# Gate-up matrices of a mixture of experts streamed in 4 MB transfers, with normed rows stored in the gather's order

**Profiler page.** The page is one execution under the profiler, slowest core; times in us unless marked ns, Lnnn a source line. Parts: engine busy times, 40 slices in busy tenths (PEclk is TensorE's granted clock), DMA queues, the critical chain, the costliest instruction groups (busy, mean ns, idle before and its releaser), DMA issues.

```text
span 1225.8 us, 14701 instructions
## 1 busy us (share of the span) xinstructions
PE 1182.8 (96%) x5911; PEld 623.8 (51%) x5911; DVE 296.7 (24%) x674; ACT 143.1 (12%) x284; POOL 46.2 (4%) x82
## 2 busy tenths in 40 slices
PE   8999999999999999999989999999998999989996
PEld 7888678877443444444343434343443434433432
DVE  4343311223123122121213131313121222212222
ACT  2122111002001101000101010010100000000012
POOL 3032310000000000000000000000000000000000
PEclk9999999999999999999989999999999999999999
DMA  9652775474999999999999999999999999999995
GB/s 323 234 206 97 245 258 208 138 274 167 409 389 422 427 427 428 429 429 428 429 429 430 429 428 428 428 428 427 428 428 428 429 429 428 428 428 428 428 418 217
DMA packets 65902, 450.85 MB, mean 368 GB/s; under 512 B 4449, under 2 KB 35469, under 8 KB 40768
## 3 DMA queue, kind: packets, MB, share of 16 engines
q1 hardware_dynamic: 62432, 438.95, 86.8%
q0 software_dynamic: 3088, 10.77, 2.7%
q10 hardware_dynamic: 344, 0.61, 0.1%
HBM read 444.46 MB, written 6.08 MB: 368 GB/s over the span
## 4 chain that ended last, share of the span: by engine, by line
PE 73%; DMA 24%; DVE 2%; ACT 0%; issue 0%; POOL 0%; DVEq 0%; SPq 0%; POOLq 0%
DMA ring<-in_w_down 24%; PE psum L957 21%; PE psum L968 19%; PE psum L890 19%; PE psum L1040 5%; PE psum L1028 2%; PE psum L1069 1%; PE psum L1070 1%; PE psum L1057 0%; PE psum L756 0%; PE psum L771 0%; PE psum L913 0%; PE psum L958 0%; DVE normed L1832 0%; PE psum L744 0%
## 5 line engine op out<-in xcount | busy, mean ns | idle before, releaser
L957 PE MATMUL psum<-ring,x_T 128*64 128x512 f32 x768 | 350.3, 599 | 0.8 <-DMA ring<-in_w_gate_up 0.4
L958 PE MATMUL psum<-ring,x_T 128*64 128x512 f32 x768 | 350.4, 599 | 0.0
L968 PE MATMUL psum<-ring,act_T 128*64 128x512 f32 x736 | 174.6, 629 | 25.4 <-DMA ring<-in_w_down 25.4
L957 PEld LDWEIGHTS psum<-ring,x_T 128*64 128x64 f32 x768 | 99.4, 137 | 191.1 <-issue 180.6
L890 PE MATMUL psum<-u_T,ring 128*128 128x264 f32 (+1 forms) x576 | 136.2, 391 | 0.0
L1755 DVE TENSOR_TENSOR hg<-psum,params 128x512 f32<-128x512 f32 x32 | 22.1, 692 | 436.7 <-PE psum L1028 436.7
L1040 PEld LDWEIGHTS psum<-one_hot,normed 128*128 128x128 f32 x816 | 101.0, 196 | 39.2 <-issue 38.3
L968 PEld LDWEIGHTS psum<-ring,act_T 128*64 128x64 f32 x736 | 56.7, 144 | 126.2 <-issue 124.7
L890 PEld LDWEIGHTS psum<-u_T,ring 128*128 128x128 f32 x576 | 107.2, 190 | 22.4 <-issue 3.5
L957 PE MATMUL psum<-late_ring,x_T 128*64 128x512 f32 x256 | 118.2, 600 | 0.0
L958 PE MATMUL psum<-late_ring,x_T 128*64 128x512 f32 x256 | 118.2, 600 | 0.0
(11 more groups left out here) (272 smaller groups left out, 871.8 us busy)
## 6 DMA issues: line engine op xcount, KB each, us to landing
ring<-in_w_gate_up SPq DMA_DIRECT2D x96, 2048.0 KB, 27.4
ring<-in_w_down SPq DMA_DIRECT2D x42, 2048.0 KB, 31.4
late_ring<-in_w_gate_up SPq DMA_DIRECT2D x32, 2048.0 KB, 28.8
late_ring<-in_w_down SPq DMA_DIRECT2D x14, 2048.0 KB, 31.5
ring<-in_w_in SPq DMA_DIRECT2D x21, 1024.0 KB, 5.3
ring<-in_w_down SPq DMA_DIRECT2D x12, 1024.0 KB, 26.9
ring<-in_state_ret POOLq DMA_DIRECT2D x8, 512.0 KB, 6.9
out<-ring POOLq DMA_DIRECT2D x8, 512.0 KB, 4.5
```

The lines of the kernel that those rows point to most:

```text
L957: mm(psum[0:CAP, 2 * j + n], x, gate, start=first, stop=final)
L958: last = mm(psum[CAP:P, 2 * j + n], x, up, start=first, stop=final)
L968: last = mm(psum[j * CAP:(j + 1) * CAP, 4 + n], hidden[:, j, 4 * h + i], w, start=h == 0 and i == 0, stop=h == 1 and i == 3)
```

**Starting point.**

| what | before |
|---|---|
| median of three runs | 1227.98 us |
| profiled execution, time / span | 1227.6 us / 1225.8 us |
| PE (TensorE matmul) busy | 1182.8 us, 96% |
| mean granted TensorE clock | 0.984 |
| DMA, whole span | 450.85 MB, 368 GB/s |
| DMA in the first of 40 slices | 323 GB/s at a busy share of 9 tenths |
| DMA from 500 to 600 us | 428 GB/s at a share of 1.01 |
| chain that ended last | PE 73%, DMA 24%, DVE 2% |
| `w_in` load (mixer, rows of 1 KB) | x21, 1024.0 KB each, 5.3 us to landing |
| gate-up load into `ring` | x96, 2048.0 KB each, 27.4 us to landing |
| down load into `ring` | x42, 2048.0 KB each, 31.4 us to landing |

**Task.**

```python
def moe(x, w_router, b_router, w_gate_up, b_gate_up, w_down, b_down):
    ...
    top_val, top_idx = lax.top_k(logits, TOP_K)
    gates = jax.nn.softmax(top_val, axis=-1)
    ...
    def expert_block(args):
        tok, e = args
        xb = x_pad[tok]
        h = jnp.einsum('rd,df->rf', xb, w_gate_up[e]) + b_gate_up[e]
        gate = jnp.minimum(h[:, :D_FF], SWIGLU_LIMIT)
        up = jnp.clip(h[:, D_FF:], -SWIGLU_LIMIT, SWIGLU_LIMIT)
        glu = gate * jax.nn.sigmoid(gate * SWIGLU_ALPHA)
        return jnp.einsum('rf,fd->rd', (up + 1.0) * glu, w_down[e]) + b_down[e]
    ...
    y = jnp.zeros((NT, D), y_sorted.dtype).at[order // TOP_K].add(y_sorted * g_sorted[:, None])
```

**Patch.** From the second body on, the four gate-up chunks of an expert are loaded as two transfers of 4 MB into two neighbouring slots, with 32 KB contiguous in HBM for a partition. Such a load waits until both slots are free, and TensorE waits for both halves at once, on a semaphore of the pair of slots. HEAD, LAST and the first body still load in halves of 2 MB, 16 KB a partition; all down loads are as they were. A partition now holds four neighbouring channels of a pair of chunks (512q + 4p + i), so ScalarE's copy writes `normed` in that order, the gather reads it contiguously, and the weights of the norm are laid out alike.

```diff
-        gu_w = ins["w_gate_up"].rearrange("l e (k p i) f -> (l e) p k (i f)", p=P, i=2)
+        gu_w = ins["w_gate_up"].rearrange("l e (k p i) f -> (l e) p k (i f)", p=P, i=4)
...
+        def gate_up_rows(e, k):
+            return gu_w[bass.ds(e, 1), :, k // 2, k % 2 * SLOT:(k % 2 + 1) * SLOT].rearrange("a p f -> p (a f)")
+
+        def load_pair(sp, p, c, b):
+
+            j, _, k = BODY[c]
+            s = chunk_slot(BODY, c, b)
+            src = gu_w[bass.ds(2 * p + j, 1), :, k // 2, :].rearrange("a p f -> p (a f)")
+            sp.dma_start(slots_of_pair(s), src).then_inc(pair_in[s // 2], 16)
...
+                    if chunks is BODY and chunks[c][1] == "gu":
+
+                        if chunks[c][2] % 2 == 0:
+                            sp.wait_ge(used, chunk_number(r, chunks, p, c + 1) - RING + 1)
+                            load_pair(sp, p, c, b)
+                        continue
                     sp.wait_ge(used, chunk_number(r, chunks, p, c) - RING + 1)
                     load_chunk(sp, chunks, p, c, b)
 
-            with sp.Fori(1, NPAIR - 1, 2) as p:
+            def stream_first_body():
+
+                for c in range(len(BODY)):
+                    sp.wait_ge(used, chunk_number(0, BODY, 1, c) - RING + 1)
+                    j, part, k = BODY[c]
+                    if part == "dn":
+                        load_chunk(sp, BODY, 1, c)
+                    else:
+                        s = chunk_slot(BODY, c)
+                        sp.dma_start(slot(s), gate_up_rows(2 + j, k)).then_inc(
+                            second_half_in[KC // 2 * j + k // 2] if k % 2 else pair_in[s // 2], 16)
+
+            stream_first_body()
+            stream(0, BODY, 2, 1)
+            with sp.Fori(3, NPAIR - 1, 2) as p:
                 for b in range(2):
                     stream(0, BODY, p + b, b)
...
-            pool.dma_start(ffn_pairs.rearrange("p (k i) -> p k i", i=2),
-                           ins["norm_ffn"].rearrange("l (k p i) -> p (l k) i", p=P, i=2)).then_inc(ffn_in, 16)
+            pool.dma_start(ffn_pairs.rearrange("p (k i) -> p k i", i=4),
+                           ins["norm_ffn"].rearrange("l (k p i) -> p (l k) i", p=P, i=4)).then_inc(ffn_in, 16)
...
-                    pe.wait_ge(expert_in[s], chunk_there(r, chunks, p, c, b))
+                    if chunks is not BODY:
+                        pe.wait_ge(expert_in[s], chunk_there(r, chunks, p, c, b))
+                    elif k % 2 == 0:
+                        pe.wait_ge(pair_in[s // 2], pair_there(r, p, c, b))
+                    elif b == 0:
+                        pe.wait_ge(second_half_in[KC // 2 * j + k // 2], 16)
...
-                    d0 = k // 2 * 2 * P + k % 2
                     for t in range(3):
                         last = mm(psum[:, bank + half, (k % 4) * P:(k % 4 + 1) * P],
-                                  normed[:, t, d0:d0 - k % 2 + 2 * P:2],
+                                  normed[:, t, k * P:(k + 1) * P],
                                   one_hot[:, t].rearrange("p j c -> p (j c)"), start=t == 0, stop=t == 2)
...
-                A(normed[0:n, t], banks((4, 6, 0)[t], 2)[0:n], ACT.Copy, scale=rstd[0:n, t:t + 1]).then_inc(xn_ready, 1)
+                A(normed[0:n, t].rearrange("p (k i c) -> p k i c", k=2, i=4),
+                  banks((4, 6, 0)[t], 2)[0:n].rearrange("p (k c i) -> p k i c", k=2, i=4), ACT.Copy,
+                  scale=rstd[0:n, t:t + 1]).then_inc(xn_ready, 1)
```

More of the change, by code:

```diff
@@ L382, in build @@
         expert_in = [sem(f"expert_in{s}") for s in range(RING)]
+        pair_in = [sem(f"pair_in{q}") for q in range(RING // 2)]
+        second_half_in = [sem(f"second_half_in{i}") for i in range(4)]
         stored, y_out = sem("stored"), sem("y_out")
@@ L465, in chunk_number, with pair_there, slots_of_pair @@
             return PASS * r + len(BODY) * (p - 1) + len(HEAD) + c
+        TWO_BODIES = (NPAIR - 2) // 2
         def chunk_there(r, chunks, p, c, b=0):
-            before = c if chunks is HEAD else len(HEAD) + b * len(BODY) + c
-            whole = 16 * (PASS // RING) * r + 16 * (before // RING + 1)
+            before = 16 * (1 + TWO_BODIES + 2) * r
             if chunks is HEAD:
-                return whole
-            return whole + 16 * len(BODY) // RING * (p - b - 1)
+                return before + 16
+            if chunks is LAST:
+                return before + 16 * (1 + TWO_BODIES + 1 + c // RING)
+            return before + 32 + 8 * (p - b - 1)
+        def pair_there(r, p, c, b):
+            return 16 * 2 * TWO_BODIES * r + 16 * (1 + BODY[c][0]) + 16 * (p - b - 1)
+        def slots_of_pair(s):
+            return ring[:, s * SLOT:(s + 2) * SLOT] if s < RING_EARLY else late_ring[:, (s - RING_EARLY) * SLOT:(s - RING_EARLY + 2) * SLOT]
+        def gate_up_rows(e, k):
[5 more added lines that the diff above has]
+            sp.dma_start(slots_of_pair(s), src).then_inc(pair_in[s // 2], 16)
         def load_chunk(sp, chunks, p, c, b=0):
@@ L480, in load_chunk @@
                 e = 2 * (0 if chunks is HEAD else p) + j
-                src = gu_w[bass.ds(e, 1), :, k, :].rearrange("a p f -> p (a f)")
-                sp.dma_start(slot(s), src).then_inc(expert_in[s], 16)
+                sp.dma_start(slot(s), gate_up_rows(e, k)).then_inc(expert_in[s], 16)
                 return
```

**Predicted.** The prediction took the DMA engines to bound the expert stage at about 429 GB/s. From 1228 us it took off 4.3 us for fewer packets and added 1 us of idle queue, giving 1224.5 us, range 1217 to 1231 us.

**Effect.** New time over old: 0.9959, so close to no change.

The changed kernel takes 1221.54 us (median of five runs, 1220.86 to 1221.64); the kernel before, beside it, 1227.27 us (1226.23 to 1229.21). The ratio is 0.9959, 95% interval 0.9948 to 0.9970: faster by 0.41%, some 5 us. The profiled execution took 1221.64 us, with a span of 1219.9 us.

What follows compares the result with a forecast made beforehand.

Steps and rivals of the forecast that it cites:

- What bounds the kernel, and the main cause: Expert stage: the DMA engines bound it at about 429 GB/s, 58.7 us a body; packets twice as long save about 4.3 us.
- a fixed 10 ns a packet: Weight stream: estimated fixed time per packet, from a straight line through 48 ns at 1 KB and 611 ns at 16 KB.
- The gather and the reordered copy lie beside the stream: Gather and copy of the normed rows: they read and write as much as before, so they don't move the end.
- One us of idle queue at the second body: Load queue, second body: pairs waiting for two free slots leave a lead of a chunk or less; 1 us allowed.
- the 5.2 us forecast: Second expert of a body: its pairs' loads start one gate-up chunk later, 5.2 us.
- The waits only move: TensorE, expert stage: it also waits at the second expert's first pair, but its spare 4.5 us a body only move there.
- The way to a slower kernel: Second body: both delayed pairs find an empty queue, longer packets bring nothing; up to 8 us idle, 1236 us; slower had 0.18.

**Why the prediction was right, and where it missed.**

It forecast 1224.5 us in a range of 1217 to 1231, 3.5 us faster, and faster by over 0.2% as the likeliest outcome. Measured were 1221.54 us beside 1227.27 us, 0.41% less.

**What bounds the kernel, and the main cause: right.** The kernel became faster because its stream of weights, which bounds the expert stage, goes in packets of 32 KB instead of two of 16 KB, and each packet carries a fixed cost. That is what the prediction said. In the traces a packet of 1 KB takes a median of 46 ns, one of 16 KB 613 to 614 ns and one of 32 KB 1216 ns: merging two saves 10 to 12 ns. A body (the work on one pair of experts) merges 32 pairs of packets on each engine, and the bodies came 58.44 us apart for 58.74. Over the 13 bodies that have the long packets, 0.30 us each is 3.9 us, where 4.3 us had been forecast from a fixed 10 ns a packet. What shows the cause is the kernel that kept the 4 MB transfers, the waits and the gather and put packets of 16 KB back: 0.9992 of the time before, bodies 58.7 us apart, where the full change has 0.9959 and 58.4. The difference of the two ratios, 0.0033, is 4.0 us. Larger transfers gave nothing: two transfers of 2 MB for each one of 4 MB, also with packets of 16 KB, came to the same 0.9992. One reading was too smooth: about 429 GB/s was said of every slice from the eleventh on, but the first three of them moved 409, 389 and 422 GB/s. The stream is steady only from the fourteenth.

The Trainium skill, DMA: Bandwidth & Descriptors, section Why small descriptors are slow (HBM only), names a fixed overhead of about 3 cycles per packet. At the 850 MHz which the same page of the Trainium skill has for the fabric, that is an estimate of 3.5 ns. The 10 to 12 ns measured here are more, and the measurement decides; they hold at 16 KB too, where the overhead is under 2% of a packet. By the section Where 436 GB/s comes from of the same page of the Trainium skill the ports end at 435.2 GB/s; the stream after moved 429 to 432 GB/s over stretches of 100 us, which agrees with it as a ceiling of the average and would leave little more to be had this way. Single slices of the profile reach 437 GB/s. The same section of the Trainium skill lets the HBM side, about 358 GB/s, bind such loads; the 431 GB/s measured here lie above that.

**The gather and the reordered copy lie beside the stream: right for the time, wrong in its reason.** The reason given was that both read and write as much as before. But the order counts: a gather's matmul shortened from 281 to 275 ns, a body whose weights are there takes 53.9 us for 54.2, and from the first gather to the first down pair it takes 62.45 us for 63.28, 0.8 us less. This gain is lost again in the wait for the stream: with the order alone changed in the kernel before, it took 934.0 us from the first gather to the end for 934.1, and the ratio of the times was 0.9997 (0.9988 to 1.0006). What the reordered copy prevents was not seen at all. Without it the new layout of the channels would be gathered at a stride of 16 bytes, and that kernel takes 1281.7 us, 4.55% more than before, with TensorE on 97% of the chain that ended last.

**One us of idle queue at the second body: this term was not there.** The prediction added 1 us because a pair of chunks is issued only when both of its slots are free. The pairs of the second expert are indeed issued later, 4.5 us against the rest of the body (first at 394.70 us in the trace after; 392.60 before, less the 2.4 us by which all of the body is early), close to the 5.2 us forecast. But the queue still had work. From 350 to 430 us it ran clearly short in one window only, with a DMA share of 0.81 after and 0.80 before. With packets of 16 KB the kernel took 1224.65 us when it waited for both slots and 1224.58 us with each half issued and waited for on its own.

**The waits only move: right.** The time for which TensorE waits for the stream, some 4 us a body, went from a down pair (4.03 us) to three gate-up pairs (1.99, 1.20 and 0.96 us), and the time between bodies stayed that of the stream. The way to a slower kernel, 1236 us by an emptied queue and no gain from longer packets, happened in neither half.

**The sum.** As written, 1228 - 4.3 + 1 is 1224.7 us and not 1224.5; the forecast does not hang on this. Without the 1 us of idle queue it would have been 1223.7 us, 4.3 us faster. The packets give 3.9 us by the bodies. In the profiled executions it takes 929.8 us from the first gather to the end after the change, for 933.8 us with 4 MB transfers of 16 KB packets and 934.1 us before. The ratio says 5.0 us (3.7 to 6.4). The 4 us of the packets lie within that interval; whether some 1 us more comes from elsewhere stays open. With halves of 16 KB packets issued and waited for on their own, the ratio was 0.9986 (0.9978 to 0.9995), a small gain without longer packets that no trace explains. The two profiles differ by 5.9 us, of which about 1.6 us is a later first gather in the execution of before, after a stretch at a lower granted clock (0.91 and 0.88). With the order alone changed in the kernel before it started at 290.40 us instead of 291.69, so this most likely belongs to that one execution.

**What to carry to other kernels.**

Where the DMA share is 1.00 and TensorE waits for weights, longer rows can give only the fixed time of the packets that they save. Read it from the trace as twice the time of the short packet less the time of the long one (here twice 613 to 614 ns less 1216 ns, 10 to 12 ns), and multiply it by the packets that each engine saves. The size of the transfer, 2 or 4 MB, made no difference here at equal packets, with several transfers in the queue (about 30 us from issue to landing, while a chunk of 2 MB takes some 4.9 us). Before changing how channels lie over partitions, look at what reads the other operand: float32 weights were loaded by TensorE at a stride of 8 bytes almost as fast as contiguous ones and at 16 bytes not, so keep the stride small or store the operand in the new order. And try a load cut into halves of 64 neighbouring partitions with care: here the stream fell from 431 to 247 GB/s.

**What the runs showed that was not expected.**

- In the gather TensorE loads float32 weights of 128x128 in 192 ns contiguous, 196 ns at a stride of 8 bytes and 330 ns at a stride of 16 bytes (medians). Two of the transposes differ as well: 139 ns contiguous (`gated`), 209 ns at 16 bytes (`h_raw`). The Trainium skill, SBUF — State Buffer, section Door 1: The DMA port swizzle, has lines of 16 bytes in SBUF that need at least two hits each to be read at full rate. Two elements a line at 8 bytes and one at 16 bytes fit that, and the traces agree with it. The same passage of the Trainium skill counts a stride of 4 float32 as free, and there the measurement differs: that stride took 330 ns for 192. That the lines are the reason is argued and not shown.
- With two loads of 64 neighbouring partitions in place of each one of 128, the stream moved 247 GB/s where it had moved 431 (the down loads, still of 128 partitions, included), a packet of 32 KB took 2547 ns instead of 1216, and the kernel 1873 to 1950 us.
